# Down products of one expert between the two halves of the next expert's up products

### Which function is being tuned?

```
def expert_block(args):
    toks, wts, e = args
    hid = x_pad[toks] @ w1[e] + b1[e]
    glu = jnp.minimum(hid[..., :D_FF], SWIGLU_LIMIT)
    lin = jnp.clip(hid[..., D_FF:], -SWIGLU_LIMIT, SWIGLU_LIMIT)
    act = glu * jax.nn.sigmoid(SWIGLU_ALPHA * glu) * (lin + 1)
    return (act @ w2[e] + b2[e]).astype(jnp.float32) * wts[:, None]
```

### What was edited?

The down products of expert e - 1 are issued after k 3 of the up products of expert e instead of after k 7, for experts 3 to 31. The transfers are issued in that order too: first half of `w1`, `w2` of the expert before, second half of `w1`.

```diff
-        def load_up(i, e):
+        def load_up(i, e, parts=range(2)):
 
-            for c in range(2):
+            for c in parts:
                 if c == 0:
                     sp.wait_ge(w1_used, i * (KT - 1) + (5 - KT))
                 else:
...
         with sp.Fori(3, E) as i:
-            load_up(i, expert_of(i))
+            load_up(i, expert_of(i), [0])
             load_down(i - 1, expert_of(i - 1))
+            load_up(i, expert_of(i), [1])
...
             up_start(e, n, same_banks)
+            down_at = KT if isinstance(i, int) and e < 3 else KT // 2
             for k in range(KT):
+                if k == down_at:
+                    down(e - 1, groups_at(i, r - 1))
                 up(e, n, k, groups_at(i, r), pieces=PIECES.get(i * PERIOD + r, 4) if isinstance(i, int) else 4)
-            down(e - 1, groups_at(i, r - 1))
+            if down_at == KT:
+                down(e - 1, groups_at(i, r - 1))
```

### Where does the old version spend its time?

How to read it: one execution, slowest core, us unless ns; L and a number is a source line. 1 busy time by engine, 2 the same in 40 slices (tenths; PEclk the granted TensorE clock), 3 DMA queues, 4 the chain that set the end, 5 groups by cost and what they waited for, 6 DMA issues and landing times.

```text
span 1697.4 us, 33246 instructions
## 1 busy us (share of the span) xinstructions
PE 1591.3 (94%) x14185; PEld 838.9 (49%) x14185; DVE 658.3 (39%) x1163; ACT 203.8 (12%) x438; POOL 390.8 (23%) x432
## 2 busy tenths in 40 slices
PE   7999999999999998999899998989899998989887
PEld 5778887556668854343333333433333333333334
DVE  5665658456454435531312221312313222313125
ACT  2211113223120011010000000100000000000001
POOL 1542233011038414121121121121211211211201
PEclk9999999999999998999999999999999999999999
DMA  7443333111133354899999999999999999999996
GB/s 263 152 137 90 121 114 98 41 50 53 37 134 97 111 235 143 341 402 427 427 420 428 417 422 415 416 421 430 422 395 428 424 425 409 420 426 426 421 427 277
DMA packets 91985, 498.21 MB, mean 294 GB/s; under 512 B 9296, under 2 KB 58688, under 8 KB 74016
## 3 DMA queue, kind: packets, MB, share of 16 engines
q1 hardware_dynamic: 78320, 463.06, 67.5%
q0 software_dynamic: 13040, 32.61, 5.5%
q10 hardware_dynamic: 496, 0.56, 0.1%
HBM read 477.56 MB, written 23.89 MB: 295 GB/s over the span
## 4 chain that ended last, share of the span: by engine, by line
PE 70%; DMA 24%; issue 2%; DVE 2%; POOL 1%; ACT 0%; SPq 0%; POOLq 0%; ACTq 0%; DVEq 0%
PE PS L2422 26%; DMA ring<-in_w 21%; PE PS L526 9%; PE PS L2434 7%; PE PS L2303 6%; PE PS L2040 5%; PE PS L2208 3%; PE PS L2328 3%; PE PS L2248 2%; PE PS L2268 2%; DMA ring<-y_dram 1%; PE PS L2252 1%; PE PS L2237 1%; PE PS L1992 1%; DMA x_sb<-in_x 1%
## 5 line engine op out<-in xcount | busy, mean ns | idle before, releaser
L2422 PE MATMUL PS<-ring,mix_sb 128*32 128x512 f32 x5376 | 617.2, 618 | 53.2 <-DMA ring<-in_w 51.8
L2422 PEld LDWEIGHTS PS<-ring,mix_sb 128*32 128x32 f32 x5376 | 175.9, 114 | 476.6 <-issue 398.2
L2434 PE MATMUL PS<-ring,hm_sb 128*32 128x256 f32 x5376 | 296.6, 379 | 1.6 <-DMA ring<-in_w 1.6
L1861 DVE TENSOR_TENSOR low_sb<-PS,low_sb 128x1536 f32<-128x1536 f32 (+1 forms) x32 | 49.9, 1558 | 604.5 <-PE PS L2422 604.5
L2434 PEld LDWEIGHTS PS<-ring,hm_sb 128*32 128x32 f32 x5376 | 173.4, 110 | 132.1 <-issue 18.9
L999 POOL COPY ints<-ints 128x3 int32 (+1 forms) x30 | 5.6, 187 | 673.2 <-ACT hm_sb L1236 673.2
L1230 ACT ACTIVATE hm_sb<-hm_sb 128x768 f32<-128x768 f32 (+1 forms) x32 | 24.5, 766 | 707.5 <-DVE hm_sb L1863 707.5
L944 POOL DMA_INDIRECT mix_sb<-xt_dram,ints x84 | 86.6, 1030 | 66.1 <-issue 22.5
L970 POOL DMA_INDIRECT y_dram<-hm_sb,ints x80 | 80.9, 1011 | 43.6 <-POOL ints L999 24.6
L1874 DVE STREAM_TRANSPOSE hm_sb<-mix_sb 128x768 f32<-128x768 f32 (+1 forms) x32 | 45.5, 1421 | 81.8 <-PE PS L2434 81.8
L2208 PE MATMUL PS<-hm_sb,ring 128*128 128x512 f32 x128 | 58.4, 599 | 0.0
(11 more groups left out here) (404 smaller groups left out, 1710.3 us busy)
## 6 DMA issues: line engine op xcount, KB each, us to landing
ring<-in_w SPq DMA_DIRECT2D x58, 4096.0 KB, 20.0
ring<-in_w SPq DMA_DIRECT2D x72, 2048.0 KB, 20.9
ring<-in_w_in SPq DMA_DIRECT2D x24, 512.0 KB, 5.3
ring<-in_w_in SPq DMA_DIRECT2D x8, 1024.0 KB, 5.2
y_dram<-at_sb POOLq DMA_DIRECT2D x4, 2048.0 KB, 10.7
ring<-in_w SPq DMA_DIRECT2D x8, 1024.0 KB, 6.9
ring<-y_dram SPq DMA_DIRECT2D x3, 2048.0 KB, 22.7
x_sb<-in_x SPq DMA_DIRECT2D x8, 512.0 KB, 8.6
```

What stands on the lines that cost most here:

```text
L1861: V.tensor_tensor(hid, PS[:, at:at + g, :], b1_row.unsqueeze(1).broadcast_to([P, g, 2 * QR]), ALU.add).then_inc(hid_used, 1)
L2422: last = nc.tensor.matmul(PS[32 * j:32 * j + 32, at + t, :].rearrange("p (c n) -> p c n", c=2), xgT[n][:, k, 32 * t:32 * t + 32], w1_c[k][ ...
L2434: last = nc.tensor.matmul(PS[32 * j:32 * j + 32, Y_BANK + t, 0:QR], actT[:, k, 32 * t:32 * t + 32], w2_in[k // 2][:, k % 2, j * QR:(j + 1) ...
```

### What were the times without the change?

| | before |
|---|---|
| median of 3 runs (lowest to highest) | 1698.58 us (1697.41 to 1699.0) |
| profiled execution, its own time | 1698.98 us |
| span of its profile | 1697.4 us |
| TensorE busy (PE) | 1591.3 us, 94% |
| up products, L2422 | 617.2 us busy, 53.2 us idle before them |
| down products, L2434 | 296.6 us busy, 1.6 us idle before them |
| bytes moved, mean | 498.21 MB, 294 GB/s |
| share of the chain that ended last | PE 70%, DMA 24% |

### Did it help?

The kernel now needs 0.6% more time.

| | before | after |
|---|---|---|
| median | 1698.79 us (4 runs, 1697.41 to 1699.66) | 1708.97 us (4 runs, 1708.87 to 1709.12) |
| ratio, 95% interval | | 1.006 [1.0044, 1.0076] |
| profiled execution, span of its profile | 1698.98 us, 1697.4 us | 1708.87 us, 1707.3 us |

What follows compares the result with a forecast made beforehand. The prediction took the saturated transfers to bound the expert stage, with TensorE's slack nearly used up. Late transfers, likeliest about 11 us, plus a few microseconds at most at the end, gave 1710 us, range 1695 to 1736.

Steps and rivals of the forecast that it cites:

- The transfers are the limit, and the change has nothing to win from them: Expert stage: DMA engines busy throughout the window shown at 421 GB/s; the change moves no bytes, so nothing to win.
- TensorE gets a wait of about 1.9 us per expert: Before each bias product TensorE waits for VectorE's bank read: about 1.9 us, 28 experts, some 53 us against 51.2 slack.
- The shortest half expert covers the activation: Half an expert's up products cover the activation narrowly: 7.1 us needed, shortest half 7.08 us plus the bias product.
- the two limits add in places: Expert stage: TensorE's and the transfers' limits add with one expert of buffer; transfers start 0 to 30 us late, likeliest 11.
- the last activation loses its cover: Kernel end: the last expert's chain is no longer under the down products before it, a few microseconds at most.

### Why the kernel became slower, and the prediction against it

The main cause is the order of the last transfers. The down weights of expert 30, one 4 MB block, now go through the queue ahead of the second half of the up weights of expert 31. At 421 GB/s that is 10 us. The last up products, the activation, the last down products and the final sum all hang on that half. Swapping only these transfers in the kernel before, with every product where it was, cost 9.5 us (1707.94 against 1698.43 us, ratio 1.0053 with the interval 1.0037 to 1.007); the whole change cost 10.2 us. With the swap the last half was first used at 1652.62 us, against 1644.30 before; counted from VectorE's first read of the expert stage (711.38 and 713.18 us) it came 10.1 us later, as much as 4 MB take. For the 28 experts before the last, the new order of transfers and products together cost 2.2 us in all. At the end, the block that feeds the longest chain must not stand behind one that feeds a shorter one.

The Trainium skill's page "DMA: Bandwidth & Descriptors" says in "Queues, rings and completion order" that each DMA engine takes the descriptors of one issuing engine's ring in their order. The trace agrees: with the swap the down weights, issued from 1622.24 us on, had landed at 1642.8 us, and the half issued behind them at 1627.73 us was first used at 1652.62 us, with the transfers at 421 GB/s from 1640 to 1650 us.

Point by point:

- *The transfers are the limit, and the change has nothing to win from them.* Right. The DMA share is 1.00 at 421 GB/s from 1300 to 1480 us before and after.
- *TensorE gets a wait of about 1.9 us per expert, some 53 us, which its slack of 51 us takes.* Right for each expert, smaller in sum. The 24 waits outside the head of TensorE's loop took 1.9 us each on average: 2.03 us where the read takes 1.76, so the 0.3 us of signalling, for which the prediction had no row, is borne out. The four waits at the loop head became shorter, 14.5 us in sum instead of 21.6. So the idle time before the bias products rose from 21.6 to 60.3 us, by 38.7, and the waits for weights fell by 31.9 us.
- *The shortest half expert covers the activation.* Right: nowhere from 700 to 1640 us do the down products wait for it.
- *With the slack used up nearly to the microsecond the two limits add in places, likeliest 11 us.* Wrong, and this is the first of two steps that failed. The slack was not used up: 19.3 us of waits for weights were left. It is also larger than the waits show. With some 31 us of extra bias products in the kernel before and no order changed, the kernel took 0.9 us more (0.2 to 3.6 by the interval): the waits for weights fell by 15 us, and the up products were busy for 16.5 us less, at a granted clock of 0.98 instead of 0.96. The 28 experts other than the last cost 2.2 us by the traces (from VectorE's first read of the stage to the first product on the last half are 943.04 us with the whole change and 940.84 us with the new order for the last expert alone) and 2.35 us by the medians (1708.97 and 1706.62 us). A loss of about that size stands where the new order begins: 411 instead of 422 GB/s from 740 to 820 us, 2.1 us. That this gap is all of the 2.2 us is only argued. The limits do add when TensorE gets still more: with the new order for experts 3 to 30 and the old one for the last, some 31 us of extra bias products made the kernel 7.4 us slower (1711.13 against 1703.73 us).
- *At the end the last activation loses its cover, a few microseconds at most.* Wrong in mechanism and size, and the second step that failed. With the products as before, so with the cover, and only the last transfers swapped the kernel was 9.5 us slower. The lost cover itself cost nothing by the traces: from the first product on the last half to the end of the span are 54.6 us with it and 52.9 us in the kernel that has the last expert wholly in the new order, where the down products of expert 30 are done by then. The prediction followed the order of the products to the end and not that of the transfers, which it put at nothing.
- *The time, 1710 us.* The measured 1708.97 lies near it by luck, because two wrong terms nearly make up for each other: the stage was put at about 11 us and is 2.2; the end was put at a few at most and is 8.1 us (the new order for the last expert alone) to 9.5 us (its transfers alone).

### What carries over to other kernels?

When transfers are saturated and pass through a ring, reordering them in the loop has little to win (here it cost about 2 us over 28 experts), but it decides what lands last. Look at the last turn by itself: which block feeds the longest chain after it, and what stands ahead of it in the queue. Switching between two orders can cost a gap of its own. It did where the new order began (364 instead of 421 GB/s for 20 us) and, in the kernel that went back to the old order for the last expert, where it ended (206 GB/s for 10 us); it did not where the last expert alone was switched (421 GB/s or more from 1620 to 1650 us). And a wait added to an engine with slack can cost next to nothing until the slack is gone.

### What was not expected of the hardware?

The clock after short waits was not expected. After 2.03 us of idle time 64 up products took 8.75 us at a granted clock of 0.79 (1202 to 1210 us, with the change); after 2.06 us of idle time 96 took 10.48 us at a granted clock of 1.00 (1168 to 1179 us), so the same wait went with either. The two levels are 1.2 and 2.4 GHz, and 0.79 is a mixture over the stretch. Over the stage it cost nothing: the granted clock from 730 to 1640 us was 0.97 after and 0.96 before. In the kernel before with only the last transfers swapped, TensorE waited 10.4 us for the last half; behind that wait the granted clock was 0.59 over 10 us, and 64 such products took 9.86 us instead of 7.07. The Trainium skill's page "TensorE: Matmul & The Clock Gate", "What's actually happening", says that a gate on the clock follows how busy the array has been of late; the fall after the long wait agrees with that.

The wait at the head of TensorE's loop, up to 5.8 us four times before the change (21.6 us in sum), was up to 4.2 us after it (14.5 us in sum), with VectorE's read inside it. Why it is shorter was not tried.
